# First products' weights in half slots, one between every two slots of the modulation

### What does this kernel compute?

```python
silu_c = jax.nn.silu(c)
mod_l = jnp.split(silu_c @ w_mod[l] + b_mod[l], 6, axis=-1)      # w_mod: 2048 x 12288
hl = modulate(rms_norm(xl, norm1_g[l]), mod_l[0], mod_l[1])      # h * (1 + scale) + shift
zl = hl @ w_in[l] + b_in[l]                                      # w_in: 2048 wide on the input side
...
a1, a2 = jnp.split(a, 2, axis=-1)                                # a: the first 2048 columns of zl
u = a1 * jax.nn.sigmoid(a2)
```

### What does the change do?

The product slots are halved: one holds 512 rows of w_in by 256 columns (the first half of a ring slot is filled, 512 KB) and feeds one bank. There are 24 of them in place of 12, and the rounds 0 to 2 go M M M P M P M P M P M P; round 3 is six P. The opening has 56 slots in place of 44; bytes and matmuls are the same. The turn of the rows (`lead_columns`) stood between the two banks of the last product slot of a round; it now stands between the k-tiles 1 and 2 of the last half slot. The loads of GpSimd (`CHUNK_AT`) keep their place relative to the opening's end.

```diff
-    for _i in range(3):
-        OPENING += _mod[:2 + (_i > 0)] + [("product", _g, _i, 0)]
-        _mod = _mod[2 + (_i > 0):]
-OPENING += [("product", 3, i, 0) for i in range(3)]
-OPENS = (A2, A2 + 512, A1)
+    for _i in range(6):
+        _n = 3 if _i == 0 else 1
+        OPENING += _mod[:_n] + [("product", _g, _i, 0)]
+        _mod = _mod[_n:]
+OPENING += [("product", 3, i, 0) for i in range(6)]
+OPENS = (A2, A2 + 256, A2 + 512, A2 + 768, A1, A1 + 256)
...
-            def load(src, s, width, wait=True):
+            def load(src, s, width, wait=True, size=2048):
...
-                dst = ring[:, s, :].rearrange("p (k n) -> p k n", n=width)
+                dst = ring[:, s, 0:size].rearrange("p (k n) -> p k n", n=width)
...
-                    load(wi[:, 4 * g:4 * g + 4, OPENS[s]:OPENS[s] + 512], j % 4, 512)
+                    load(wi[:, 4 * g:4 * g + 4, OPENS[s]:OPENS[s] + 256], j % 4, 256, size=1024)
...
-                _, g, i, _ = OPENING[q]
-                w = slot(q % 4, 512)
-                c = "act" if i < 2 else "dve"
-                for h in range(2):
-                    b = 2 * i + h
-                    if h == 1 and mid is not None:
+                _, g, b, _ = OPENING[q]
+                slot(q % 4, 2 * P)
+                w = ring[:, q % 4, 0:1024].rearrange("p (k n) -> p k n", n=2 * P)
+                c = "act" if b < 4 else "dve"
+                if g == 0:
+                    take(b, c)
+                    pe.matmul(psum[:, b, :], OPENZERO[:, 0:P], OPENZERO[:, :], start=True, stop=False)
+                for k in range(4):
+                    if b == 0:
+                        pe.wait_ge(sem("input_tile"), n["input_tile"].next())
+                    if k == 2 and mid is not None:
                         mid()
...
-                    open_product(q, lead_columns if i == 2 and g < 3 else None)
+                    open_product(q, lead_columns if i == 5 and g < 3 else None)
...
-                before = CHUNK_AT[j] - 1
+                before = len(OPENING) + CHUNK_AT[j] - 1
```

More of the change, by code:

```diff
@@ L114 @@
 CHUNK_PARTS = tuple(g for g in range(24) if g not in (10, 11, 12, 20))
-CHUNK_AT = (44, 44, 45, 45, 46, 46, *(47 + g for g in CHUNK_PARTS), *(32 + x for x in (39, 39, 39, 40, 40, 40, 42, 42, 42, 43, 43, 43, 44, 44, 44, 45, 45, 45,
+CHUNK_AT = (0, 0, 1, 1, 2, 2, *(3 + g for g in CHUNK_PARTS), *(x - 12 for x in (39, 39, 39, 40, 40, 40, 42, 42, 42, 43, 43, 43, 44, 44, 44, 45, 45, 45,
             46, 46, 46, 47, 48, 48, 48, 48, 49, 49, 49, 49, 50, 50, 50, 50, 51, 51, 51, 51)))
@@ L592, in open_product @@
             def open_product(q, mid=None):
-                _, g, i, _ = OPENING[q]
-                w = slot(q % 4, 512)
-                c = "act" if i < 2 else "dve"
-                for h in range(2):
-                    b = 2 * i + h
-                    if h == 1 and mid is not None:
-                        mid()
[L601 to L613, removed]
+                _, g, b, _ = OPENING[q]
[9 more added lines that the diff above has]
+                    if k == 2 and mid is not None:
+                        mid()
+                    for m in range(2):
+                        mm = pe.matmul(psum[:, b, m * T:(m + 1) * T], w[:, k, m * P:(m + 1) * P],
+                                       HL[:, 4 * g + k, :], start=False, stop=g == 3 and k == 3 and m == 1)
+                        if k == m == 0:
+                            leave(mm, q % 4)
+                if g == 3:
+                    mm.then_inc(sem(full(c, b)), n[full(c, b)].up())
             def turn_tokens(nat, k, b, c):
```

### Where does the old version spend its time?

One profiled execution on the slowest core, in us unless ns is written; L12 is line 12 of the kernel. 1 busy time (PEld: TensorE's weight loads), 2 busy tenths in 40 slices (PEclk: granted clock), 3 DMA queues, 4 the chain that ended last, 5 costly groups with the idle time before them and its releaser, 6 DMA issues.

```text
span 3198.6 us, 47003 instructions
## 1 busy us (share of the span) xinstructions
PE 3127.8 (98%) x20687; PEld 2766.9 (87%) x20698; DVE 1744.8 (55%) x2691; ACT 339.4 (11%) x644; POOL 60.5 (2%) x116
## 2 busy tenths in 40 slices
PE   6899999999999999999999999999999999999998
PEld 3588854478889999999999999989988898899998
DVE  1039855412216577766666677763211164996665
ACT  1010000013230000011110000001002101100010
POOL 0000000020000000000000000000000000000000
PEclk9899998999999999999999999999999999999999
DMA  8888865774445555755555555555355554554443
GB/s 303 289 263 267 270 214 185 262 184 119 125 125 158 170 162 171 181 160 171 171 159 167 164 171 170 162 144 145 107 145 134 144 170 132 146 145 119 119 144 120
DMA packets 656599, 548.01 MB, mean 171 GB/s; under 512 B 23909, under 2 KB 619456, under 8 KB 647693
## 3 DMA queue, kind: packets, MB, share of 16 engines
q1 hardware_dynamic: 628224, 467.69, 49.1%
q0 software_dynamic: 10832, 70.41, 6.0%
q10 hardware_dynamic: 17341, 6.90, 0.9%
HBM read 542.75 MB, written 2.22 MB: 170 GB/s over the span
## 4 chain that ended last, share of the span: by engine, by line
PE 94%; DMA 4%; DVE 2%; issue 0%; ACT 0%; ACTq 0%; SPq 0%; DVEq 0%; POOLq 0%
PE psum L451 39%; PE psum L483 13%; PE psum L472 9%; PE psum L544 5%; PE psum L608 3%; DMA arena<-w_mod 2%; PE psum L851 2%; PE psum L850 2%; PE psum L844 2%; PE psum L510 2%; PE psum L841 2%; PE psum L839 2%; PE psum L849 2%; PE psum L836 2%; PE psum L721 1%; PE psum L503 1%
## 5 line engine op out<-in xcount | busy, mean ns | idle before, releaser
L451 PE MATMUL psum<-arena,ring 128*128 128x256 f32 (+2 forms) x5632 | 1298.5, 391 | 7.9 <-DVE arena L2089 7.2
L451 PEld LDWEIGHTS psum<-arena,ring 128*128 128x128 f32 x5632 | 1066.5, 191 | 221.1 <-issue 84.5
L483 PE MATMUL psum<-arena 128*128 128x128 f32 x3584 | 409.5, 275 | 0.3 <-DVE arena L1693 0.3
L483 PEld LDWEIGHTS psum<-arena 128*128 128x128 f32 x3584 | 404.7, 192 | 0.5 <-DVE arena L1693 0.5
L472 PE MATMUL psum<-arena,ring 128*128 128x128 f32 x2688 | 309.4, 275 | 0.0
L472 PEld LDWEIGHTS psum<-arena,ring 128*128 128x128 f32 x2688 | 305.0, 192 | 0.3
L1681 DVE TENSOR_TENSOR arena<-ring 128x2048 f32<-128x2048 f32 x56 | 128.3, 2292 | 187.8 <-PE psum L483 187.7
L1821 DVE SCALAR_TENSOR_TENSOR arena<-arena,cvec 128x2048 f32<-128x2048 f32 x60 | 141.0, 2350 | 78.8 <-DMA arena<-w_mod 77.5
L544 PE MATMUL psum<-ring,arena 128*128 128x128 f32 x1536 | 173.2, 275 | 0.0
L544 PEld LDWEIGHTS psum<-ring,arena 128*128 128x128 f32 x1536 | 172.5, 192 | 0.5 <-issue 0.4
L1662 DVE TENSOR_TENSOR arena<-arena 128x512 f32<-128x512 f32 (+6 forms) x248 | 122.7, 495 | 15.6 <-DVE arena L2546 5.8
(11 more groups left out here) (315 smaller groups left out, 3014.3 us busy)
## 6 DMA issues: line engine op xcount, KB each, us to landing
ring<-w_ff SPq DMA_DIRECT2D x128, 1024.0 KB, 5.9
ring<-w_in SPq DMA_DIRECT2D x104, 1024.0 KB, 6.4
arena<-w_mod POOLq DMA_DIRECT2D x64, 1024.0 KB, 6.7
ring<-ab_w_in SPq DMA_DIRECT2D x56, 1024.0 KB, 5.6
ring<-cd_w_in SPq DMA_DIRECT2D x48, 1024.0 KB, 5.8
ring<-w_mod SPq DMA_DIRECT2D x32, 1024.0 KB, 8.1
ring<-w_o SPq DMA_DIRECT2D x16, 1024.0 KB, 5.7
ring<-ab_w_out SPq DMA_DIRECT2D x16, 1024.0 KB, 5.7
```

The lines of the kernel that those rows point to most:

```text
L451: mm = pe.matmul(psum[:, s, m * N:(m + 1) * N], w[:, k, m * P:(m + 1) * P], x(k)[:, 0:N], start=(j == 0), stop=(j == kt - 1))
L483: mm = pe.matmul(o, tb[:, i, j, :], x(t, j), start=(j == 0), stop=(j == HT - 1))
```

### What were the times without the change?

| | before |
|---|---|
| median of 3 runs | 3202.68 us |
| profiled execution | 3200.63 us |
| its span | 3198.6 us |
| PE busy over the span | 3127.8 us (98%) |
| PE busy, 40 to 80 us | 33.36 of 40 us |
| PE busy, 80 to 120 us | 33.16 of 40 us |
| PE busy, 160 to 200 us | 36.54 of 40 us |
| PE busy, 200 to 240 us | 40.00 of 40 us |
| opening's products (L608), busy | 94.7 us, 384 instructions |
| opening's mod products (L574), busy | 38.7 us, 256 instructions |

### What was expected?

The prediction took a loop through one ring slot to bound rounds 0 to 2: 41 us a round becoming 34 saves 21 us, plus 4 from low-clock products, so 3202.7 - 25 = 3177.7 us, predicted as 3178, range 3167 to 3191.

### Faster or slower?

New time over old: 0.9955, so close to no change.

| | before | after |
|---|---|---|
| median, in one comparison | 3205.95 us | 3189.72 us |
| runs | 6 | 6 (3186.44 to 3195.89) |
| ratio, 95% interval | | 0.9955 [0.9941, 0.9969] |
| span of the profiled execution | 3198.6 us | 3184.4 us |
| opening's last product ends | 199.6 us | 188.4 us |

Five of the six runs of before lie between 3200.07 and 3208.70 us; one of 3273.57 us, 2.3% above the fastest, is left out of the ratio. The kernel is 0.45% faster, about 14 us, where 25 were forecast.

What follows compares the result with a forecast made beforehand.

Steps and rivals of the forecast that it cites:

- What bounds the opening before: Rounds 0 to 2: a loop through one ring slot, product, release and landing, with a period of 13.1 us.
- Three of them and the turn's 1.68 make 41 us a round: Rounds 0 to 2 before the change: three loop periods of 13.1 us plus the turn's 1.68 us give 41 us each.
- 34 us a round: Rounds 0 to 2 after: 30.7 us of matmuls, 2 to 3 us waiting at the start, perhaps 1 of jitter; 21 us saved.
- 11.5 MB at 387 GB/s: Each of rounds 0 to 2: its bytes need 29.8 us on the wire, under the 30.7 us of matmuls.
- 4 us from products at the low clock: Opening: TensorE, left waiting, ran products at a low granted clock, one 8.86 us instead of 7.10; 4 us more saved.
- The turn stays hidden: Turn in a round's last half slot: ScalarE's copy needs under 1 us, and two k-tiles give 1.8 us.
- All of it shifts forward: Behind the opening: TensorE is busy without a gap, other engines follow its slots, so the whole 25 us gain carries through.
- both theories: Loads halved, first to fourth turn: wire bytes limit, 99 to 102 us; loads' fixed time limits, 107 to 110 us.

### Why was the prediction right in its direction and too high in its size?

The kernel is 14 us faster (ratio 0.9955, 0.9941 to 0.9969) because the change broke up a loop in which TensorE waited for the product weights: its waits for w_in in the opening fell from 18.3 to 8.0 us, and the opening ends at 188.4 us instead of 199.6. I forecast 25 us: a round of 41 us that becomes one of 34, three times, so 21 us, and 4 us more from products at the low clock. The loop was seen rightly, but all three sizes were off. The step that cost most is the 41 us, in which the loop was counted three times a round where it turns twice.

- **What bounds the opening before** was said to be a loop through one slot: with M M M P and four slots, a product's weights go into the slot that the product before has just left, and 7.10 us of product, 0.99 us and 5.05 us of landing follow each other. The trace shows this loop. Half slots alone, in the old order, brought the kernel to 0.9981 only (0.9972 to 0.9991), and its opening to 195.7 us, since the waits went over to the mod slots that stand together (14.2 us). So the new order is needed too; the new order with whole slots was not run.
- **"Three of them and the turn's 1.68 make 41 us a round"** is the step that failed. A round has three products, but the first stands behind two mod slots and not three, and its weights go into a slot that a mod load held. It doesn't wait, as the trace of the kernel before shows in the rounds 1 and 2 (L574 are mod slots, L608 products, L588 the turn; the wait before a line stands in brackets):

```profile
93.86 1.92 PE L574 MATMUL psum<-ring,cvec 128*32 128x512 f32 x16
95.72 7.17 PE L608 MATMUL psum<-arena,ring 128*128 128x256 f32 x32
...
108.99 8.86 PE L608 MATMUL psum<-arena,ring 128*128 128x256 f32 x32 [2.24 <-DMA ring<-w_in]
...
125.46 6.27 PE L608 MATMUL psum<-arena,ring 128*128 128x256 f32 x16 [4.90 <-DMA ring<-w_in]
131.56 1.84 PE L588 MATMUL psum<-pick,arena 128*128 128x2 f32 x16
133.27 3.70 PE L608 MATMUL psum<-arena,ring 128*128 128x256 f32 x16
136.90 1.92 PE L574 MATMUL psum<-ring,cvec 128*32 128x512 f32 x16
138.75 7.17 PE L608 MATMUL psum<-arena,ring 128*128 128x256 f32 x32
```

  Three products of 7.10 us, two times 0.99 and 5.05, the turn's 1.68 and two mod slots' 1.85 are about 37 us, by the same figures. The rounds 1 and 2 took 43.2 and 41.9 us because their products ran 4.5 and 4.8 us longer than 7.10 us each (the granted clock was 0.88 in both rounds, a mean of TensorE's two levels, 2.4 and 1.2 GHz), and one landing 1.5 us longer. So the three rounds' 124.0 us agree with the 123 of the forecast by luck. With 30.7 us of matmuls a round, the forecast had 31 us of waits in the three rounds to win back; TensorE waited 23.7 us for loads in them.
- **Round 0** shows how little the lengths alone tell. It took 38.9 us before and 40.2 after. These are the windows of the two, from turn to turn (before first; the first figure behind the length is TensorE's busy time, the last three are granted clock, DMA share and GB/s):

```profile
49.48:88.40 38.92, 29.67 (x173) 19.84 (x174) 3.10 (x10) 4.97 (x6) 0.00 (x0) 0.96 0.91 329
49.66:89.87 40.21, 35.17 (x184) 22.88 (x183) 3.11 (x10) 2.39 (x3) 0.00 (x0) 0.87 0.86 300
```

  Its waits fell, from 9.2 to 5.0 us, but its busy time rose by 5.5 us: the turn stands 1.7 us later in the work, the first half product ran at the low clock (5.67 us against 3.45), and the rest isn't itemized. That half product is asked for at 53.6 us, behind ctx and sgu_w, and waited for 4.6 us. With it moved ahead, the wait went to mod slots and round 0 took 41.1 us; with ctx and sgu_w moved away, 37.5; with these away and the half products' loads issued ahead, 36.2. How much belongs to the place, how much to ctx and how much to the clock isn't settled.
- **"34 us a round"** had 3.3 us of waits a round in it, 10 us in all; TensorE waited 13.2 us for loads after the change. So the waits fell by 10.5 us and not by 21. The rounds 1 and 2 took 36.1 and 38.0 us. The mis-sized terms are the landing and the flow. A half load was to land in about 3.7 us, by taking its share of bytes off the 5.05 us of a full one; its median was 4.8 us from 92 to 132 us, with 1 MB loads on the wire beside it. It was 3.7 us when the mod loads beside it were cut to 512 KB. And 11.5 MB at 387 GB/s took the peak slices of the kernel before for a flow that holds; the rounds ran at 323 and 298 GB/s with a DMA share of 0.95 and 0.89. At 323 GB/s the 11.5 MB of round 1 alone are 35.7 of its 36.1 us. With the mod loads cut to half, slots and hand-overs unchanged, the two rounds took 33.6 and 33.1 us, with no wait for a mod slot. In round 2 the wire wasn't full (0.89), so bytes are not all of it there. Issuing the half products' loads some 4 us sooner at full bytes gave 72.3 us for the two instead of 74.1, and pieces of 2 KB instead of 1 KB 73.0, both within the chance of a trace.
- **4 us from products at the low clock** came about for the products (busy 91.1 us instead of 94.7) and not for TensorE: from the first turn to the opening's end its whole busy time fell by 0.8 us only, from 126.0 to 125.2, as that of the mod products rose from 24.8 to 27.5. With 10.5 us of waits this makes the 11.2 us of the opening.
- **"The turn stays hidden"** held: after it TensorE goes on with the last two k-tiles and never waits for ScalarE or VectorE there.
- **"All of it shifts forward"** held within what can be seen. Of the 14 us, 11.2 are in the opening. Behind it the profiled executions of all these kernels last between 2994.1 and 3005.1 us, in no order that follows their openings, so the other 3 us can't be told from chance.

The Trainium skill, page "DMA: Bandwidth & Descriptors", section "Specifications", has about 358 GB/s as the HBM limit of one core, half of what two cores share. By its number the 11.5 MB would be estimated at 32 us a round. This kernel runs on one core. Its 40 us window of before, with 352 GB/s at a share of 0.96, lies under that figure, but the first 20 us of that window had 377 GB/s, and slices of 5 us 387 to 402: for a core by itself the measurement decides against it as a bound.

The same page, in the section "Anatomy of one DMA — SWDGE (gpsimd) path", gives a fixed part of about 2.0 us beside bytes over 436 GB/s, for loads that GpSimd issues; the ring's loads are issued by SyncE. By that a 512 KB load would be estimated at 3.2 us and a 1 MB load at 4.4; this case's traces had 3.7 us with light loads beside it, and 5.0 to 5.1 us for a full one that nothing held up, 0.5 to 0.7 us more.

### What carries over to other kernels?

When a slow consumer uses every k-th slot of a ring of k slots, its load waits for its own last use and can't run beside that work; here half slots and another order together broke the loop, and half slots alone brought less than half of the gain. Then count the turns of such a loop over a whole round, at its seams too, and check the count against the waits that the trace lists: a round's length is no check, as a lower clock can make up for a wait that isn't there. Price what is gained by the flow that a whole round holds in company, not by the best slices, and by the waits that are there, repeat by repeat. A wait that leaves one slot and shows up at the next may be a sign of bytes: taking bytes away with the hand-overs unchanged is a way to see it. With the mod loads halved it showed plainly; with the half products' loads halved the result fitted both theories.

### What was not expected of the hardware?

- Slices of 5 us reached 387 to 402 GB/s, 20 us of full loads, with ctx and sgu_w among them, 377, and 40 us 352 at a share of 0.96; the changed kernel's round 1 had 323 at a share of 0.95. With the product loads' pieces doubled to 2 KB the flow from first to fourth turn was 310 GB/s against 307, both at 0.90, so the piece length isn't the reason; what is wasn't isolated.
- The same 512 KB load took 3.7 us from issue to landing beside 512 KB loads, 4.8 beside 1 MB loads, and 8.35 when it was issued some 4 us sooner, right behind one.
- A wait of 4.6 us stood ahead of the first half product, which took 5.67 us against 3.45 for the next; the granted clock was 0.61 from 61.2 to 67.5 us. A wait doesn't always bring this: in the kernel before, a wait of 3.66 us was followed by sixteen instructions in 3.62 us at the full clock, and one of 3.46 us by sixteen in 5.35. What decides it wasn't isolated.
